# Two gate combinations placed ahead of three operand low parts in VectorE's order, in a folded matrix product

### What does this kernel compute?

```
h = rms_norm(x, norm_g[l])
proj = jnp.einsum('bsd,de->bse', h, w_in[l])
q, k, v, z_a, u_b, z_b, g_a, g_b = jnp.split(proj, offsets, axis=-1)
...
y_a = jnp.einsum('bsc,cd->bsd', attn, w_branch_a[l])
...
y_b = jnp.einsum('bsc,cd->bsd', pool, w_branch_b[l])
merged = jax.nn.sigmoid(g_a) * y_a + jax.nn.sigmoid(g_b) * y_b
x = x + jnp.einsum('bsd,de->bse', merged, w_out[l])
...
return rms_norm(x, final_norm_g)
```

### What does the change do?

In the steps j = 3 to 6 of VectorE's program, the two combinations "ga second" (it adds the bank z into the second half of "ga", then multiplies "ga" by the row factors) and "gb second" (it adds the bank x into the second half of "gb", then multiplies that half) stand ahead of the low parts of A12, S2 and a of step j + 1. Before, "ga second" stood behind those of A12 and S2, and "gb second" behind that of a. No instruction is added, removed or resized; steps 2 and 7 have orders of their own, which stay.

```diff
@@ -1100,11 +1100,11 @@
                 operand_lo(j + 1, "A11")
                 operand_lo(j + 1, "S1")
                 merge_lo(j - 1)
+                folded_output(j, "ga second")
+                folded_output(j, "gb second")
                 operand_lo(j + 1, "A12")
                 operand_lo(j + 1, "S2")
-                folded_output(j, "ga second")
                 operand_lo(j + 1, "a")
-                folded_output(j, "gb second")
                 operand_lo(j + 1, "S4")
                 operand_lo(j + 1, "S3")
```

### What does the profiler show before the change?

One profiled execution on the slowest core, in us unless ns is written; L12 is line 12 of the kernel. 1 busy time (PEld: TensorE's weight loads), 2 busy tenths in 40 slices (PEclk: granted clock), 3 DMA queues, 4 the chain that ended last, 5 costly groups with the idle time before them and its releaser, 6 DMA issues.

```text
span 338.1 us, 4971 instructions; the slowest of 8 cores (334.2 to 338.1 us)
## 1 busy us (share of the span) xinstructions
PE 326.4 (97%) x1822; PEld 281.6 (83%) x1822; DVE 251.0 (74%) x445; ACT 190.3 (56%) x364; POOL 46.6 (14%) x46
## 2 busy tenths in 40 slices
PE   8799999999999999999999999989999999999992
PEld 4588878889898998988778899979989899888882
DVE  2498279757698989988789988999797866613445
ACT  3698097436687877787497435545545453311222
POOL 2003100000203527157330000000000000000010
PEclk9899999999999999999999999999999999999998
DMA  7956123221101042011793131356070546300113
GB/s 154 306 165 251 62 65 114 72 76 65 46 18 62 11 125 62 15 57 64 250 268 105 63 124 63 120 193 221 30 248 9 181 125 196 115 2 0 56 68 124
DMA packets 13207, 36.79 MB, mean 109 GB/s; under 512 B 1664, under 2 KB 3328, under 8 KB 13184
## 3 DMA queue, kind: packets, MB, share of 16 engines
q1 hardware_dynamic: 12896, 36.29, 33.6%
q10 hardware_dynamic: 288, 0.20, 0.2%
HBM read 34.38 MB, written 2.10 MB: 108 GB/s over the span
## 4 chain that ended last, share of the span: by engine, by line
PE 84%; DVE 6%; issue 3%; DMA 3%; ACT 1%; SPq 1%; POOLq 0%; POOL 0%; ACTq 0%; DVEq 0%
PE bank L1501 18%; PE bank L1503 18%; PE bank L1502 18%; PE bank L1655 5%; PE bank L1658 5%; PE bank L1657 5%; PE bank L1623 3%; PE bank L1534 3%; DMA arena_f<-in_x_t 3%; DVE w_lo L981 2%; PE bank L1608 2%; PE bank L1636 2%; PE bank L1635 2%; PE bank L1610 2%; PE bank L1536 1%
## 5 line engine op out<-in xcount | busy, mean ns | idle before, releaser
L1501 PE MATMUL bank<-h_hi,w_hi 128*128 128x512 f32 (+1 forms) x192 | 69.9, 364 | 0.1
L1502 PE MATMUL bank<-h_lo,w_hi 128*128 128x512 f32 (+1 forms) x192 | 68.8, 358 | 0.0
L1503 PE MATMUL bank<-h_hi,w_lo 128*128 128x512 f32 (+1 forms) x192 | 68.8, 358 | 0.0
L972 DVE TENSOR_TENSOR w_lo<-raw,w_hi 128x1024 fp32r<-128x1024 f32 (+1 forms) x33 | 40.7, 1242 | 21.9 <-ACT w_hi L610 21.9
L1655 PE MATMUL bank<-h_hi,w_hi 128*128 128x256 f32 x144 | 40.6, 282 | 1.4 <-DVE arena_f L1053 1.4
L1501 PEld LDWEIGHTS bank<-h_hi,w_hi 128*128 128x128 f32 x192 | 36.2, 188 | 5.8 <-DVE w_lo L972 0.8
L1503 PEld LDWEIGHTS bank<-h_hi,w_lo 128*128 128x128 f32 x192 | 36.2, 188 | 5.7
L1658 PE MATMUL bank<-h_hi,w_lo 128*128 128x256 f32 x144 | 40.7, 282 | 0.0
L1657 PE MATMUL bank<-h_lo,w_hi 128*128 128x256 f32 x144 | 40.6, 282 | 0.0
L1502 PEld LDWEIGHTS bank<-h_lo,w_hi 128*128 128x128 f32 x192 | 36.2, 189 | 4.7
L610 ACT ACTIVATE w_hi<-raw 128x1024 fp32r<-128x1024 f32 (+1 forms) x33 | 31.2, 959 | 14.6 <-PE bank L1503 14.5
(11 more groups left out here) (176 smaller groups left out, 725.4 us busy)
## 6 DMA issues: line engine op xcount, KB each, us to landing
raw<-in_w_in SPq DMA_DIRECT2D x31, 512.0 KB, 4.3
raw<-in_w_ab SPq DMA_DIRECT2D x8, 512.0 KB, 3.8
raw<-in_w_out SPq DMA_DIRECT2D x8, 512.0 KB, 4.3
arena_f<-in_x_t SPq DMA_DIRECT2D x8, 384.0 KB, 9.5
arena_f<-in_x_t SPq DMA_DIRECT2D x4, 512.0 KB, 5.2
arena_f<-in_x SPq DMA_DIRECT2D x4, 512.0 KB, 5.7
out<-arena_f SPq DMA_DIRECT2D x6, 256.0 KB, 2.0
raw<-in_w_in SPq DMA_DIRECT2D x8, 128.0 KB, 8.0
```

Of the source, the lines that this page charges most:

```text
L972: nc.vector.tensor_tensor(w_lo[:, tile_slot(t), 0:n], raw[:, w % RAWS, 0:n], w_hi[:, tile_slot(t), 0:n].bitcast(F32), ALU.subtract).then_i ...
L1501: nc.tensor.matmul(dst, a[0], b[0], start=start, stop=False)
L1502: nc.tensor.matmul(dst, a[0], b[1], start=False, stop=False)
L1503: return nc.tensor.matmul(dst, a[1], b[0], start=False, stop=stop)
```

### How fast was the old version?

| | before |
|---|---|
| time, median of 3 runs | 339.06 us (338.37 to 339.81) |
| the profiled execution's own time | 340.23 us |
| span of its slowest core (core 0) | 338.1 us |
| spans of the other cores | 334.2 to 336.5 us |
| busy on core 0: TensorE matmul | 326.4 us (97%) |
| busy on core 0: VectorE | 251.0 us (74%) |
| busy on core 0: ScalarE | 190.3 us (56%) |
| mean granted TensorE clock of the cores | 0.990 to 0.998 |

### What happened to the run time?

The kernel needs nearly the same time, 0.46% less.

| | before | after |
|---|---|---|
| median of 9 runs each, same chip | 339.41 us (338.33 to 340.23) | 337.49 us (336.47 to 338.05) |
| ratio, 95% interval | | 0.9954 (0.9938 to 0.9969) |
| span of the slowest core in the profiled execution | 338.1 us (core 0) | 335.2 us (core 2) |
| TensorE matmul busy, slowest core | 326.4 us (97%) | 325.4 us (97%) |
| VectorE busy, slowest core | 251.0 us (74%) | 250.8 us (75%) |

The kernel became 0.46% faster. By the ratio that is 1.56 us of 339.41 (1.05 to 2.10).

The account below looks back on a forecast made before the run. The prediction took TensorE to bound the kernel where the change acts, with one wait of 1.40 us in step 3 to remove: 339.06 - 1.40 = 337.66 us. It predicted 337.7 us, range 336.8 to 338.9.

Parts of the forecast that it names:

- The path: Step 3, ahead of A22: TensorE's only wait in the folded steps, 1.40 us for the x bank read, goes whole.
- The size: Whole kernel: 339.06 us less the listed 1.40 us wait gives 337.66 us, a gain of 0.41%.
- The price: A12's later low part frees its raw tile later; load lands near 226.6, after sums started at 226.14; VectorE's slack absorbs it.
- The strongest way to a slower kernel: Late loads hold the weight sums about 1.5 us beyond the slack in three steps, TensorE waits: 342.2 us; slower 0.05.
- nothing would be gained or lost in the later steps: Steps after 3: nothing waits on TensorE's path and VectorE has a 1.78 us pause in hand, so no change.

### Why was the prediction right in its path, and what it got wrong?

The main cause of the gain: before, TensorE had finished the branch product of step 3 and waited, 1.40 us by the profile's list, until VectorE read the bank that the next product, A22, overwrites. VectorE was behind by then and made three low parts (operands of the next step, high part subtracted from the source), 0.60 us each by their starts, ahead of that read. With the read in front of them A22 follows the branch without a pause, on seven of the eight cores to the hundredth, and the folded steps 2 to 7 take 93.24 to 93.44 us instead of 95.00 to 95.11. Three runs show that it is this read: with the new order in steps 4 to 6 only, the wait stayed at 1.4 us and the steps at 94.90 to 95.10 us; with "ga second" alone moved ahead, at 1.4 and 94.87 to 95.09 us; with the read one low part earlier, the wait fell to 0.80 and the steps to 94.30 to 94.50 us.

The steps of the prediction, one by one:

- The path: the one TensorE wait in the folded steps, in step 3, would go whole. It did.
- The size: the sum took the listed 1.40 us for the gain. That term was too small; the folded steps became 1.75 us shorter on the slowest cores. The times alone, a gain of 1.56 us (1.05 to 2.10), would not tell the two apart; the traces do. The list counts idle time from the recorded end of the last matmul, but back to back the next one starts before that end: 0.23 us after the start of one recorded as 0.39 to 0.40 us. By the distance from the start of the branch to that of A22 the stop cost 1.57 us, and the five products behind it (A22 and the next step's A11, S1, A12, S2) took 0.09 to 0.19 us more than undisturbed ones, together 0.26 to 0.36 us beyond the list. With the read one low part earlier the stop of 0.80 us had the same surplus, 0.25 to 0.35 us, and with the new order in step 3 only stops of 0.19 to 0.61 us in step 4 had 0.35 us. The page "Perfetto Trace Analysis" of the Trainium skill says, in its section "Tensor Engine Instruction (MATMUL, LD_WEIGHTS)", that the profiled end of a TensorE instruction is an estimate, from the instruction's size and an SBUF delay, and not a measurement; the trace fits that, with records of 0.39 us whose starts lie 0.23 us apart, though the overlap alone does not show how the ends are made. That the forecast of 337.66 us still lay near the measured 337.49 is luck: 339.06 us, a median of three runs, had been taken as the start, and nine runs of the kernel before had 339.41, from which the same 1.40 leads to 338.01.
- The price: A12's low part frees a raw tile, so the load into that tile would come later, and VectorE would absorb that. It came later: line 995, the first weight sum that needs the loaded tile, has no listed wait on any core before and one on seven of eight cores after, 0.19 to 2.07 us, as on core 1 of the changed kernel,

```profile
225.27 0.69 DVE L995 TENSOR_TENSOR u<-raw 128x512 f32<-128x512 f32 x1 [2.07 <-issue]
```

  and on that core TensorE's next branch and A22 followed each other in 2.79 us, undisturbed. The strongest way to a slower kernel, 342.2 us by weight sums held up by some 1.5 us in three steps, did not come about: waits of over 0.25 us stood in one step only, that behind the reads of step 3.
- That nothing would be gained or lost in the later steps, since VectorE had a pause of 1.78 us in hand there: with the whole change it came out so, 2.79 us from branch b to A22 in each of steps 4 to 7 on all eight cores, but the reason was wrong. On core 0 before, the pause ended at 239.71 us, behind step 4's read of the bank,

```profile
236.45 0.41 DVE L1053 TENSOR_TENSOR arena_f<-arena_f,bank 128x256 f32<-128x256 f32 x1
```

  so it could not serve that read. What could was the time from there to the start of A22 at 238.79, 2.34 us, of which 0.47 are needed (222.59 to 223.06 in step 3, where A22 waited). With the new order in step 3 only, that time fell to 1.11 to 1.41 us on four cores: on core 0 TensorE came to A22 of step 4 1.75 us earlier, counted from the start of step 2, and the read 0.58 us earlier. On the other four cores, where line 995 waited 1.27 to 1.68 us for the late load, it was used up, and TensorE stopped in step 4. There the folded steps took 93.89 to 94.31 us, against 93.24 to 93.44 with the whole change. That kernel took 0.9974 (0.9958 to 0.9990) of the time before, where the whole change has 0.9954 (0.9938 to 0.9969); these intervals overlap, so it is the traces that part the two. The new order in steps 4 to 6 gains nothing by itself; it keeps what step 3 won from being given back.

The busy share of TensorE says nothing of all this: it is 97% before and after. The Trainium skill, "Perfetto Trace Analysis", section "Identifying the Most-Contended Engine", warns that matmul busy time is a poor measure of how close a kernel is to its limit, because matmuls are pipelined; here 1.75 us went and the share stayed.

What stays open is whether the new order in step 4 is enough for that, without steps 5 and 6. With the new order in steps 3 and 4 only, on a chip where the granted clock was 0.944 to 0.956, the ratio was 0.9995 (0.9974 to 1.0017), with no stop of TensorE for the read at line 1053. A TensorE so much slower may have left VectorE the time that it lacked in step 3 before, so that there was nothing to win; no trace of the kernel before was taken on that chip, so this is argued and not shown. A second run of that kernel, with a granted clock of 0.89 on four cores, decides nothing either.

### What carries over to other kernels?

Where one engine's read frees a buffer that the bound engine waits for, put it ahead of work that is wanted later; but follow what that work frees in turn, here a raw tile for the next load, and see whether the next round has the slack for it. Price a stop of TensorE by the starts of the matmuls around it, compared with the same place in an undisturbed step, not by the idle time listed. When several rounds are changed alike and only one of them had a wait, try the change in that round alone: the others may be what holds the gain.

### What did the hardware show that was not expected?

A stop of TensorE cost 0.25 to 0.36 us beyond its listed length, whether that was 0.19, 0.80 or 1.40 us: 0.16 to 0.17 us because the next matmul would have started before the recorded end of the last, the rest in the five products that followed (A22 to the next step's S2), 7.21 to 7.31 us instead of 7.12, with the granted clock at 1.00. Of that rest some 0.10 us is the first matmul alone: the second started 0.22 us behind it before (223.06 to 223.28) and 0.12 us behind it after (220.15 to 220.27). On core 5 of the changed kernel A22 of step 3 even came 0.11 us late and its five products took 0.10 us more with no idle time listed at all.

The kernel before differed between sessions by more than this change gains: it took 338.14 and 339.41 us where TensorE's clock was granted at about 0.99 on average, and 346.72 us on another chip, where that was about 0.95.
